# Hybrid SSD / gated-MLP decoder block on eight cores: a sixteenth load buffer, twelve weight units loaded by halves, and one group's loads held longer

## The chip, the cores and the metric

One Trainium2 chip, all eight cores, one launch. The metric is the device time of the slowest core in microseconds (us). Below, PE is the tensor engine, PEld its weight load, DVE the vector engine, ACT the scalar engine, POOL the GpSimd engine and SP the sync engine, which here issues almost all DMAs.

## What is computed

A decoder block in float32 on x of 512 tokens by 1024 channels. With n = rms_norm(x), one projection of 1024 by 9248 columns gives z, (x, B, C), dt, (u, v) and two gates; then

```
y_a = ssd_branch(z, xbc, dt)          # causal conv, SiLU, Mamba-2 scan in chunks of 128, gate by silu(z), rms_norm
y_b = sgu_branch(gelu(uv + b))        # u * (W_causal @ layer_norm(v) + b), by chunks of 128
h = x + (sigmoid(g_a) * (y_a @ w_a) + sigmoid(g_b) * (y_b @ w_b)) @ w_out
up = causal_dwconv(rms_norm(h) @ w_up)
out = rms_norm(h + (silu(a_up) * v_up) @ w_down)
```

## The kernel before

Each core computes the last 64 tokens of its own prefix of the sequence (with two more before them for the short convolution: 66 rows), and no core talks to another. What every earlier token must supply (the channels x and B of the scan, the v of the gating unit) is computed by each core for itself, with 512 columns (the "wide" products); everything else has 66 rows (the "narrow" products).

**Weights as units.** All weights are read once, as NU = 85 units of 1 MB (128 partitions by 2048 floats, four blocks of 512). The list ORDER fixes the order in which the units are loaded and used: B, C, z0, X0, u, z1, X1, gb, z2, X2, ga, z3, X3, pa and V mixed, pb, wo, then the up and down units. "X10, X11" are the two halves (of the contraction) of the second X group, and so on. U[name] is a unit's number. `units_done` counts the units that PE has finished.

**Buffers.** Unit u goes to buffer u % LOADS, with LOADS = 15. SP issues the loads in order from one queue: unit u waits until unit u - 15 is done, or, where HELD says so, a later one. HELD is made from BURSTS: the buffers of X11 to z21 are given back together when z21 is done, those of X21 to z31 when z31 is done.

```
BURSTS = [("X11", "z21"), ("X21", "z31")]
HELD = {n: U[last] for first, last in BURSTS for n in range(U[first], U[last] + 1)}
```

**Wide units.** The units in SPLIT (B, X0 to X3, V) are multiplied with a split into a high and a low part. For each quarter of such a unit ACT copies the high part (`hi_to`, line 426, four buffers `whi`), DVE subtracts it (`lo_to`, line 614, `wlo`), and PE makes three products (lines 1023 to 1025 for X and B, 1230 to 1237 for V). Quarters are numbered through: the quarters of X20 are 24 to 27.

**Narrow units.** `window` (line 1046) makes 32 blocks of a unit, which stand in the trace as 64 matmuls and 64 weight loads. It takes the weights straight from the load buffer.

**Around an X group j.** ACT: the high parts, the first tap of the convolution from PSUM (`first_taps`, line 439), the gates (`per_channel`, line 477), the four SiLUs (`silus`, line 445), `square_y`, `z_rows`. DVE: the transposed x times its weight (`turned_x`, line 768) with a low part after each, `norm_rows` (line 661), `taps` (line 673), `scan`, `skip` (line 756), and low parts again. PE: the two X units, then narrow units with `scan(j)` among them.

**v.** `v_rows` adds the bias `v_bias` to two tiles `va` and `vb`, applies GELU (lines 565 and 568 on ACT, 834 to 838 on DVE). The spatial weights `sp`, `sp2` and their bias `bsp` come by `load_spatial` from ACT's queue and are masked by POOL (line 396).

**Memory.** Several tiles share an address: the x columns `xk(0..3)` stand in `seg`, `va` and `vb` in `seg`, `sp`, `sp2`, `bsp` in `xs`; `v_bias` has a place of its own and is loaded by SP at unit B1 + LOADS = 16.

Of the kernel before, what the change touches and what calls it, by code (L numbers as in the profile page):

```python
# [7 lines left out]
F32R = mybir.dt.float32r  # L8
# [4 lines left out]
P = 128  # L13
W = 512
D = 1024
S = 512
# [58 lines left out]
LOADS, HIGHS = 15, 4  # L75
# [32 lines left out]
def build_program(nc):  # L108
# [16 lines left out]
    with ExitStack() as ctx:  # L125
# [24 lines left out]
        v_bias = sb("v_bias", [P, D])  # L150
# [12 lines left out]
        vboth = sb("vboth", [P, KD, P], F32R)  # L163
        xs = sb("xs", [P, 4, S])
        xw = sb("xw", [P, PT, W])
        bc = sb("bc", [P, PT, NG, ROWS])
        seg = sb("seg", [P, NH * ROWS])
# [21 lines left out]
        xk = lambda k: seg[:, k * S:(k + 1) * S] if k < 4 else xw[:, k - 4, :] if k < 7 else flat_bc[:, 0:S]  # L189
        sq = lambda k: (xs[:, k, :] if k < 4 else v_bias[:, (k - 4) * S:(k - 3) * S] if k < 6 else  # L190
# [15 lines left out]
        va, vb = seg[:, 0:D], seg[0:64, D:2 * D]  # L206
# [4 lines left out]
        mixed = four(late_part(BLOCK4))  # L211
        assert at[0] <= 2 * KD * S
# [3 lines left out]
        flat_xs = flat(xs)  # L216
        sp, sp2, bsp = (eight(flat_xs[0:n, i * KD * ROWS:(i + 1) * KD * ROWS]) for i, n in enumerate((P, 64, P)))
# [3 lines left out]
        down = v_bias[0:OWN, :]  # L221
        fnw = flat(xw)[0:OWN, 0:D]
# [20 lines left out]
        loaded = [sem(f"loaded{i}") for i in range(LOADS)]  # L243
        quarter_in = [sem(f"quarter_in{i}") for i in range(8)]
# [34 lines left out]

        def wait_loaded(eng, u, kk=0):  # L280

            if u < 2:
                eng.wait_ge(quarter_in[4 * u + kk], 16)
            else:
                eng.wait_ge(loaded[u % LOADS], 16 * (u // LOADS + (1 if u % LOADS > 1 else 0)))
# [34 lines left out]
        def _(sp_eng):  # L320
            sp_eng.dma_start(par[:, :], chan).then_inc(par_in, 16)
            for u in range(NU):
# [20 lines left out]
                if u == U["B1"] + LOADS:  # L343
                    sp_eng.dma_start(v_bias[:, :], bias_in.partition_broadcast(P)).then_inc(bias_in_place, 16)
# [68 lines left out]
        def _(act):  # L413
# [134 lines left out]
            decay_rows(NG - 1)  # L548
            hi_to(8 * NG + 20)

            def load_spatial():

                wait_bank(act, f"xt{NG - 1}{PT}")
                act.wait_ge(skip_ready, NG)
# [4 lines left out]
            def v_rows(c):  # L559
# [3 lines left out]
                if c == 0:  # L563
                    act.wait_ge(m_ready, NG)
# [884 lines left out]
```

## Time and profile before

| | |
|---|---|
| runs of the kernel before, us | 390.81, 374.0, 372.11; median 374.0 |
| the profiled execution, device time | 370.84 us |
| its span on the slowest core (6), first to last instruction | 368.8 us, so 2.0 us lie around the span |
| spans of the eight cores | 360.4 to 368.8 us |
| PE busy in the span | 326.0 us (88%) |
| DVE, ACT, POOL busy | 183.7, 119.8, 24.5 us |
| moved by DMA | 94.30 MB, mean 256 GB/s |

The trace is of one execution, on core 6 where nothing else is said. Times are counted from the start of the span. "<-issue" behind a row says that the engine stood idle before it and that no semaphore of the profile ended this idle time. A matmul row "x127" merges 127 matmuls that follow each other without a gap.

### The profile page before, as it was taken

The numbers are of one execution on the slowest core, as the hardware profiler recorded it, in microseconds if no ns is written. First come the engines' busy times: TensorE is split into PE (matmuls) and PEld (weight loads), VectorE is DVE, ScalarE is ACT, GpSimd is POOL, SyncE is SP. The second block draws the span as 40 slices with busy tenths as digits, with TensorE's granted clock in tenths as the row PEclk, the third lists the DMA queues.
The fourth block names the chain that finished last, engine by engine and source line by source line (L and its number), as shares of the span: only waits on it lengthen the run. The fifth ranks groups of instructions, "written<-read, shape, count | busy, mean of one in ns | idle before, by whom it ended". The sixth has DMA issues, their size and how long they took to land.

```text
span 368.8 us, 11239 instructions; the slowest of 8 cores (360.4 to 368.8 us)
## 1 busy us (share of the span) xinstructions
PE 326.0 (88%) x5098; PEld 274.7 (74%) x5098; DVE 183.7 (50%) x370; ACT 119.8 (32%) x212; POOL 24.5 (7%) x44
## 2 busy tenths in 40 slices
PE   4999999997999999999999799978676998777891
PEld 4777888875888998899888688767666886556760
DVE  1783979094023772378236966684000183423353
ACT  3650736267332653257422556210000110000003
POOL 1021002031000100010001000000000020000000
PEclk9999999999899999999999999999697699999997
DMA  7999169999999009950999967897999699999201
GB/s 187 287 299 350 60 217 307 346 331 331 339 341 346 14 25 325 328 241 4 305 315 363 363 246 256 260 281 234 269 340 311 172 339 321 341 345 365 92 3 28
DMA packets 15983, 94.30 MB, mean 256 GB/s; under 512 B 2048, under 2 KB 2304, under 8 KB 5568
## 3 DMA queue, kind: packets, MB, share of 16 engines
q1 hardware_dynamic: 15568, 92.92, 76.1%
q8 instruction: 40, 0.66, 0.7%
q10 hardware_dynamic: 368, 0.68, 0.6%
q14 instruction: 7, 0.06, 0.0%
HBM read 93.32 MB, written 0.26 MB: 254 GB/s over the span
## 4 chain that ended last, share of the span: by engine, by line
PE 81%; issue 9%; DVE 4%; ACT 3%; DMA 2%; SPq 0%; POOLq 0%; POOL 0%; ACTq 0%; DVEq 0%
PE narrow L1046 31%; PE wide L1023 10%; PE wide L1025 9%; PE wide L1024 9%; PE wide L1349 4%; DVE xs L673 2%; PE aux L1155 2%; DMA seg<-x_cols 2%; PE aux L1170 1%; ACT xs L439 1%; PE wide L1230 1%; PE aux L1135 1%; PE wide L1002 1%; PE wide L1001 1%; PE wide L1003 1%
## 5 line engine op out<-in xcount | busy, mean ns | idle before, releaser
L1046 PE MATMUL narrow<-late,raw 128*64 128x66 f32 x1920 | 67.7, 234 | 20.1 <-issue 19.3
L1046 PEld LDWEIGHTS narrow<-late,raw 128*64 128x64 f32 x1920 | 65.9, 148 | 24.8 <-issue 23.6
L614 DVE TENSOR_TENSOR wlo<-raw,whi 128x512 fp32r<-128x512 f32 x56 | 38.2, 694 | 51.3 <-ACT whi L426 51.2
L1023 PE MATMUL wide<-t,whi 128*128 128x512 f32 x144 | 59.9, 416 | 2.7 <-DVE t L632 2.7
L1025 PE MATMUL wide<-t,wlo 128*128 128x512 f32 x144 | 57.3, 398 | 0.0
L1024 PE MATMUL wide<-t,whi 128*128 128x512 f32 x144 | 57.1, 397 | 0.0
L426 ACT ACTIVATE whi<-raw 128x512 fp32r<-128x512 f32 x56 | 34.3, 631 | 60.7 <-PE wide L1025 48.2
L1046 PEld LDWEIGHTS narrow<-nwin,raw 128*64 128x64 f32 x1408 | 44.2, 141 | 7.5 <-issue 6.6
L1046 PE MATMUL narrow<-nwin,raw 128*64 128x66 f32 (+1 forms) x1408 | 46.3, 227 | 3.2 <-issue 2.5
L673 DVE SCALAR_TENSOR_TENSOR xs<-wide,par,xs 128x511 f32<-128x511 f32 (+2 forms) x60 | 40.2, 739 | 0.6 <-ACT xs L439 0.6
L1023 PEld LDWEIGHTS wide<-t,whi 128*128 128x128 f32 x144 | 27.7, 193 | 9.6 <-issue 4.0
L1025 PEld LDWEIGHTS wide<-t,wlo 128*128 128x128 f32 x144 | 27.6, 192 | 6.3
L1024 PEld LDWEIGHTS wide<-t,whi 128*128 128x128 f32 x144 | 27.8, 193 | 5.5 <-issue 0.2
L937 DVE TENSOR_TENSOR seg<-narrow,late 128x264 f32<-128x264 f32 x11 | 4.7, 431 | 39.2 <-PE narrow L1046 34.2
L1349 PE MATMUL wide<-raw,seg 128*64 128x512 f32 x88 | 22.6, 595 | 1.6 <-issue 1.3
L589 ACT ACTIVATE xs<-xs 128x128 f32<-128x128 f32 x11 | 3.4, 310 | 59.8 <-DVE xs L952 59.8
L439 ACT ACTIVATE xs<-wide,par 128x512 f32<-128x512 f32 x20 | 14.0, 776 | 16.8 <-DVE wide L661 16.8
L768 DVE TENSOR_TENSOR xw<-aux,wgt 128x512 f32<-128x512 f32 x12 | 8.3, 691 | 19.9 <-PE aux L1155 19.9
L1046 PE MATMUL narrow<-ys,raw 128*64 128x66 f32 x512 | 16.6, 223 | 1.5 <-issue 1.5
L1046 PEld LDWEIGHTS narrow<-ys,raw 128*64 128x64 f32 x512 | 15.6, 137 | 3.0 <-issue 3.0
L1349 PEld LDWEIGHTS wide<-raw,seg 128*64 128x64 f32 x88 | 7.5, 137 | 8.3 <-issue 7.1
L445 ACT ACTIVATE xs<-xs 128x512 f32<-128x512 f32 x20 | 11.4, 622 | 5.1 <-DVE xs L673 5.0
(195 smaller groups left out, 356.7 us busy)
## 6 DMA issues: line engine op xcount, KB each, us to landing
raw<-units SPq DMA_DIRECT2D x81, 1024.0 KB, 12.9
raw<-units SPq DMA_DIRECT2D x8, 256.0 KB, 8.0
raw<-units SPq DMA_DIRECT2D x4, 512.0 KB, 14.6
seg<-x_cols SPq DMA_DIRECT2D x4, 256.0 KB, 7.1
xw<-x_cols SPq DMA_DIRECT2D x3, 256.0 KB, 8.9
v_bias<-biases SPq DMA_DIRECT2D x1, 512.0 KB, 29.3
xs<-spatial ACTq DMA_DIRECT2D x1, 264.0 KB, 5.0
xs<-spatial_b ACTq DMA_DIRECT2D x1, 264.0 KB, 7.3
```

Of the source, the lines that this page charges most:

```text
L426: A(high(q), loaded_unit(u)[:, QUARTERS[kk]], ACT.Copy).then_inc(hi_ready, 1)
L439: A(xs[:, f, :], wide[:, f, :], ACT.Identity, bias=col(C_CAB + tile + f), scale=col(C_CAW + 72 + tile + f)).then_inc(first_tap, 1)
L445: A(xs[:, f, :], xs[:, f, :], ACT.Silu).then_inc(silu_ready, 1)
L614: V.tensor_tensor(low_unit(u)[:, part], loaded_unit(u)[:, part], high(q).bitcast(F32), ALU.subtract).then_inc(lo_ready, 1)
L673: ins = V.scalar_tensor_tensor(xs[:, f, back:S], wide[:, f, 0:S - back], col(C_CAW + 24 * (3 - back) + tile + f), xs[:, f, back:S], ALU.mu ...
L768: V.tensor_tensor(by_head(xw[:, t, :] if t < PT else xwin[:, :]), by_head(bank(f"xt{j}{t}")), per_head(w, P), ALU.mult).then_inc(free_bank ...
L1023: MM(wide[:, f, :], high(q)[:, cut], th(k, 0, S), start=first, stop=False)
L1024: MM(wide[:, f, :], high(q)[:, cut], tl(k, 0, S), start=False, stop=False)
L1025: ins = MM(wide[:, f, :], wl, th(k, 0, S), start=False, stop=last)
L1046: ins = MM(o[t * 64:(t + 1) * 64, f * n:(f + 1) * n], weights(u, kk, f * P + t * 64, f * P + (t + 1) * 64), rows(kk), start=first and kk = ...
L1155: ins = turn(b[:, f * P:(f + 1) * P], xs[:, f, t * P:(t + 1) * P], ident[:, :])
L1349: ins = MM(wide[kk * OWN:(kk + 1) * OWN, c, :], fdn[:, 2 * d + kk, :], weights(u, 2 * c + kk, 0, W), start=d == 0, stop=last)
```

## The change

- LOADS becomes 16. The memory comes from tiles that now share an address: `v_bias` moves into `seg` and is loaded by ACT's queue behind the last `decay_rows`; `xk(0..3)` go to the last load buffer; `va` and `vb` go to `xs`; `sp` and `sp2` to `xw`, `bsp` to `nwin` (loaded by SP at unit z31 + 16); `down` to `late`; `vboth` shares `seg`'s address.
- The buffer of B0 (unit 0), into which gb00 (now number 16, the first unit that needs a used buffer) goes, is given back when z11 is done. SP's queue is in order, so every load from gb00 on stands behind that.
- The twelve units from U["V10"] + 16 = 55 (up1:1) to 66 (up5:1) are loaded by halves of 512 KB: the first half of a unit waits for the first half of the unit before, the second half for the second, so that at most two halves are on their way.
- ACT makes the high parts of X20's quarters (the third X group) behind `silus(2)` instead of during X11, and DVE their low parts behind `skip(1)`.
- ACT issues `sp` and `sp2` behind the second GELU of `v_rows(0)` and two high parts, and waits for the scan's "off3" there.

The diff, cut to its core:

```
-LOADS, HIGHS = 15, 4
+LOADS, HIGHS = 16, 4
+IN_TURN, FREE = U["V10"] + LOADS, U["wo11"] + LOADS
+
+HELD[U["gb00"] - LOADS] = U["z11"]
...
+        def wait_first(eng, u):
+            eng.wait_ge(first_in[u - IN_TURN], 16)
+        def wait_second(eng, u):
+            eng.wait_ge(loaded[u % LOADS], 16 * (u // LOADS + (1 if u % LOADS > 1 else 0)))
...
+                elif IN_TURN <= u < FREE:
+                    if u > IN_TURN:
+                        wait_first(sp_eng, u - 1)
+                    sp_eng.dma_start(loaded_unit(u)[:, FIRST], units[u, :, FIRST]).then_inc(first_in[u - IN_TURN], 16)
+                    wait_second(sp_eng, u - 1)
+                    sp_eng.dma_start(loaded_unit(u)[:, SECOND], units[u, :, SECOND]).then_inc(loaded[u % LOADS], 16)
...
-                if u == U["B1"] + LOADS:
-                    sp_eng.dma_start(v_bias[:, :], bias_in.partition_broadcast(P)).then_inc(bias_in_place, 16)
+                if u == U["z31"] + LOADS:
+                    sp_eng.dma_start(bsp.rearrange("p g t -> p (g t)"),
+                                     sb_in.partition_broadcast(P)).then_inc(late_in, 16)
...
-                hi_to(8 * j + 20)
+                hi_to(8 * j + (20 if j > 1 else 16))
                 first_taps(j + 1, 4 * j)
...
                 silus(j + 1)
+                hi_to(8 * j + 20)
                 square_y(j - 1)
                 if j == 2:
                     act.wait_ge(t1_lo, KD)
+                    act.wait_ge(m_ready, 3)
...
             decay_rows(NG - 1)
+            act.wait_ge(m_ready, NG)
+            act.dma_start(v_bias, bias_in.partition_broadcast(P)).then_inc(bias_in_place, 16)
             hi_to(8 * NG + 20)
...
                 for t in range(NT):
                     turned_x(j - 1, t)
-                    lo_to(8 * j + 17 + t)
+                    if j > 1:
+                        lo_to(8 * j + 17 + t)
```

**SP, the unit loads of the second half.** Before, whole units (17 to 56, 57 to 59, 60 to 82) with two small loads between them (`late<-x_win`, `xw<-final_w`):

```order
L336 DMA raw<-units 128x2048 x40
L346 DMA late<-x_win 128x528
L336 DMA raw<-units 128x2048 x3
L349 DMA xw<-final_w 64x1024
L336 DMA raw<-units 128x2048 x23
```

Now, with the semaphores that each waits for (units 46 to 54 whole, then 55 to 57 and the first half of 58):

```order
L361 DMA raw<-units 128x2048 [waits units_done] x9
L354 DMA raw<-units 128x1024 [waits units_done]
L356 DMA raw<-units 128x1024 [waits loaded6]
L354 DMA raw<-units 128x1024 [waits first_in0,units_done]
L356 DMA raw<-units 128x1024 [waits loaded7]
L354 DMA raw<-units 128x1024 [waits first_in1,units_done]
L356 DMA raw<-units 128x1024 [waits loaded8]
L372 DMA late<-x_win 128x528
L354 DMA raw<-units 128x1024 [waits first_in2,units_done]
```

A unit is now two loads, and each has a landing in front of it. Everything behind a waiting half on SP, the two small loads too, stands behind that landing.

**ACT, around the convolution of the second X group** (`xs<-wide` are the first taps, `gb<-narrow` the gate, `xs<-xs` the SiLUs). Before:

```order
L426 ACTIVATE whi<-raw 128x512 x7
L439 ACTIVATE xs<-wide,par 128x512 x4
L477 ACT_TABLE_LOAD
L477 ACTIVATE gb<-narrow,par 128x66 x8
L445 ACT_TABLE_LOAD
L445 ACTIVATE xs<-xs 128x512 x4
L525 ACTIVATE sqacc<-zs 128x264
```

Now:

```order
L452 ACTIVATE whi<-raw 128x512 x3
L465 ACTIVATE xs<-wide,par 128x512 x4
L503 ACT_TABLE_LOAD
L503 ACTIVATE gb<-narrow,par 128x66 x8
L471 ACT_TABLE_LOAD
L471 ACTIVATE xs<-xs 128x512 x4
L452 ACTIVATE whi<-raw 128x512 x4
L551 ACTIVATE sqacc<-zs 128x264
```

Four high parts, those of X20, have moved from in front of the first taps to behind the SiLUs.

## Rows read from the trace of the kernel before

**Rows 1.** The page, granted clock and DMA share in 40 slices.

```profile
PEclk9999999999899999999999999999697699999997
DMA  7999169999999009950999967897999699999201
```

**Rows 2.** The page, instructions of PE and PEld, and the queue that carries code.

```profile
PE 326.0 (88%) x5098; PEld 274.7 (74%) x5098; DVE 183.7 (50%) x370; ACT 119.8 (32%) x212; POOL 24.5 (7%) x44
...
q8 instruction: 40, 0.66, 0.7%
```

**Rows 3.** Who PE waited for: us in total, times, longest us.

```profile
PE narrow L1046 <- issue: 23.2, 12, 3.5
```

**Rows 4.** PE over time, stretch 215 to 295: start, us, what.

```profile
254.02 1.68 PE L1046 MATMUL narrow<-late,raw 128*64 128x66 f32 x50 [1.63 <-issue]
...
261.96 6.64 PE L1046 MATMUL narrow<-late,raw 128*64 128x66 f32 x127 [3.54 <-issue]
269.38 3.95 PE L1046 MATMUL narrow<-late,raw 128*64 128x66 f32 x127 [0.77 <-issue]
275.29 3.95 PE L1046 MATMUL narrow<-late,raw 128*64 128x66 f32 x127 [1.97 <-issue]
282.58 3.35 PE L1046 MATMUL narrow<-late,raw 128*64 128x66 f32 x56 [3.34 <-issue]
```

**Rows 5.** PE over time, the same view, stretch 72 to 100.

```profile
92.69 4.56 PE L1046 MATMUL narrow<-nwin,raw 128*64 128x66 f32 x94 [2.48 <-issue]
```

**Rows 6.** Stretches: us, PE busy (matmuls), PEld, DVE, ACT, POOL, PEclk, DMA share, GB/s.

```profile
73.10:97.30 24.20, 20.69 (x408) 16.88 (x408) 13.20 (x21) 14.29 (x31) 4.31 (x6) 0.93 1.00 330
97.30:121.50 24.20, 24.20 (x126) 19.76 (x127) 6.99 (x11) 6.36 (x10) 0.00 (x0) 1.00 0.92 326
121.50:135.20 13.70, 13.70 (x454) 13.46 (x452) 13.08 (x22) 9.33 (x18) 1.23 (x1) 1.00 0.01 4
...
238.30:258.10 19.80, 16.21 (x410) 14.04 (x411) 13.46 (x33) 2.17 (x4) 1.25 (x2) 1.00 0.88 269
258.10:277.20 19.10, 12.83 (x330) 12.42 (x328) 1.75 (x5) 0.42 (x1) 0.00 (x0) 0.82 0.99 305
277.20:293.50 16.30, 12.96 (x271) 12.61 (x265) 1.41 (x5) 0.42 (x1) 0.55 (x1) 0.69 0.77 243
...
307.60:345.00 37.40, 28.06 (x675) 22.40 (x671) 11.78 (x32) 1.55 (x5) 2.28 (x5) 1.00 0.95 330
```

**Rows 7.** Unit loads issued in 46:72; to landing, of 231:241 and of 241:285.

```profile
L336 SPq DMA_DIRECT2D raw<-units x14: 328/556/3532, 46.5 to 63.2; - x14
...
DMA to landing us min/median/max: 5.4/6.0/6.9
...
DMA to landing us min/median/max: 6.2/7.7/10.9
```

**Rows 8.** Unit loads issued in 231:241; the last load; landing; PE's last unit.

```profile
L336 SPq DMA_DIRECT2D raw<-units x3: 327/328/328, 231.5 to 238.3; - x3
...
330.57 0.45 SPq L334 DMA_DIRECT2D raw<-units  x1
...
raw<-units SPq DMA_DIRECT2D x4, 512.0 KB, 14.6
...
359.27 1.94 PE L1349 MATMUL wide<-raw,seg 128*64 128x512 f32 x8 [0.29 <-POOL seg L407]
```

**Rows 9.** ACT over time, stretch 95 to 150, SiLUs of X1.

```profile
133.72 2.19 ACT L445 ACTIVATE xs<-xs 128x512 f32<-128x512 f32 x4
```

**Rows 10.** ACT, POOL and DVE over time, stretch 196 to 300, bias and spatial.

```profile
214.65 0.39 ACT L521 ACTIVATE decay<-aux 128x264 f32<-128x264 f32 x1
...
226.69 0.38 ACTq L555 DMA_DIRECT2D xs<-spatial  x1
...
235.02 0.68 POOL L396 TENSOR_SCALAR_AFFINE_SELECT xs<-xs 128x528 f32<-128x528 f32 x1 [31.98 <-DMA xs<-spatial_b]
...
225.86 0.74 DVE L834 SCALAR_TENSOR_TENSOR seg<-wide,rst,v_bias 128x512 f32<-128x512 f32 x1
```

More of the change, by code:

```diff
@@ L162, in build_program @@
         rb = sb("rb", [P, S])
-        vboth = sb("vboth", [P, KD, P], F32R)
         xs = sb("xs", [P, 4, S])
@@ L166, in build_program @@
         bc = sb("bc", [P, PT, NG, ROWS])
+        with nc.sbuf_tensor("vboth", [P, KD, P], F32R) as vboth:
+            pass
         seg = sb("seg", [P, NH * ROWS])
@@ L188, in build_program @@
         flat_bc = bc[:].rearrange("p t g r -> p (t g r)")
-        xk = lambda k: seg[:, k * S:(k + 1) * S] if k < 4 else xw[:, k - 4, :] if k < 7 else flat_bc[:, 0:S]
-        sq = lambda k: (xs[:, k, :] if k < 4 else v_bias[:, (k - 4) * S:(k - 3) * S] if k < 6 else
+        xk = lambda k: raw[LOADS - 1][:, k * S:(k + 1) * S] if k < 4 else xw[:, k - 4, :] if k < 7 else flat_bc[:, 0:S]
+        sq = lambda k: (xs[:, k, :] if k < 4 else seg[:, (k - 4) * S:(k - 3) * S] if k < 6 else
                         (xwin[:, :], flat(mm)[:, 0:S])[k - 6])
@@ L204, in late_part @@
             return late[:, at[0] - n:at[0]]
-        va, vb = seg[:, 0:D], seg[0:64, D:2 * D]
+        v_bias = seg[:, D:2 * D]
         mt, ht, n2, xt, sqh, ul, qu, pacc = (eight(late_part(KD * ROWS)) for _ in range(8))
@@ L211, in build_program @@
         mixed = four(late_part(BLOCK4))
+        down = late_part(D)[0:OWN, :]
         assert at[0] <= 2 * KD * S
@@ L215, in build_program @@
         scaled_rows = seg[:, KF * OWN:KF * OWN + 2 * BLOCK4].rearrange("p (b f r) -> p b f r", b=2, f=4)
-        flat_xs = flat(xs)
-        sp, sp2, bsp = (eight(flat_xs[0:n, i * KD * ROWS:(i + 1) * KD * ROWS]) for i, n in enumerate((P, 64, P)))
+        flat_xs, flat_xw = flat(xs), flat(xw)
+        va, vb = flat_xs[:, 0:D], flat_xs[0:64, D:2 * D]
+        sp, sp2 = (eight(flat_xw[0:n, i * KD * ROWS:(i + 1) * KD * ROWS]) for i, n in enumerate((P, 64)))
+        bsp = eight(flat(nwin)[:, 0:KD * ROWS])
         cv = flat_xs[:, 0:8 * OWN].rearrange("p (b f n) -> p b f n", b=2, f=4)
@@ L220, in build_program @@
         down_low = flat_xs[0:OWN, D:2 * D]
-        down = v_bias[0:OWN, :]
-        fnw = flat(xw)[0:OWN, 0:D]
+        fnw = flat_xw[0:OWN, 0:D]
         sink = xwin[0:OWN, :]
@@ L243, in build_program @@
         loaded = [sem(f"loaded{i}") for i in range(LOADS)]
+        first_in = [sem(f"first_in{i}") for i in range(FREE - IN_TURN)]
         quarter_in = [sem(f"quarter_in{i}") for i in range(8)]
@@ L284, in wait_loaded @@
             else:
-                eng.wait_ge(loaded[u % LOADS], 16 * (u // LOADS + (1 if u % LOADS > 1 else 0)))
+                if IN_TURN <= u < FREE:
+                    wait_first(eng, u)
+                wait_second(eng, u)
         def wait_quarter_used(eng, q):
@@ L563, in v_rows @@
                 if c == 0:
-                    act.wait_ge(m_ready, NG)
+                    wait_bank(act, f"xt{NG - 1}{PT}")
+                    act.wait_ge(skip_ready, NG)
                 A(vb[:, cut], wide[64:P, 2 * c + 1, :], ACT.Copy).then_inc(vb_low, 1)
@@ L568, in v_rows @@
                     A(v[:, cut], v[:, cut], GELU).then_inc(wide_free[2 * c + i], 1)
-                    if c == 0 and i == 0:
+                    if c == 0 and i == 1:
+                        hi_to(8 * NG + 22)
                         load_spatial()
-                    if c == 0 and i == 1:
                         hi_to(8 * NG + 24)
@@ L831, in v_rows @@
                 if c == 0:
-                    dve.wait_ge(m_ready, NG)
+                    wait_bank(dve, f"xt{NG - 1}{PT}")
                     dve.wait_ge(bias_in_place, 16)
```

5 lines of the change are left out of this document (1 added, 4 removed).

## The prediction

> **What bounds the kernel now.** I read the slices first, then PE's waits, then PE over time, then stretches. PE is busy in 88% of the span [rows 2], so time can come only from its idle stretches and from its clock. The slices show where: the granted clock is at full (2.4 GHz) nearly everywhere and falls in slices 29, 31 and 32 (counted from 1), and the DMA share is nine tenths or more in most slices and zero in slices 14, 15 and 19 [rows 1]. PE's own waits are not for an engine: 23.2 us in 12 waits stand as "issue" in front of the narrow matmuls, the longest 3.5 us [rows 3].
>
> What these waits are, the timeline tells. In the stretch after the pb units PE makes 127 matmuls, stops, makes 127 more, stops again [rows 4]. With its weight loads a piece of 128 matmuls is 256 instructions. The queue that carries code moved 40 packets for 2 x 5098 = 10,196 instructions of PE and PEld, 255 instructions and 16.5 KB a packet [rows 2]. So PE stops where a packet of its own code ends, and waits for the next. I call such a piece a code block.
>
> Whether it must wait depends on the loads. Between 121.5 and 135.2 the DMA share is 0.01, PE makes 454 matmuls in 13.7 us and is busy in all of it [rows 6]: a block of narrow units takes 13.7 x 128 / 454 = 3.9 us and its successor is there in time. With unit loads on the way, blocks start at 254.02, 261.96, 269.38, 275.29 and 282.58 [rows 4]: four blocks in 28.6 us, 7.1 us each. A code packet that takes 7 us from request to arrival costs a narrow block 7.1 - 3.9 = 3.3 us (rounded); a wide group, 126 matmuls in 24.2 us without any idle time under a DMA share of 0.92 [rows 6], hides it wholly. Behind the longest gaps the clock halves to 1.2 GHz: it is granted at 0.82 and 0.69 in the stretches that hold the 3.54 and 3.34 us gaps [rows 4, 6].
>
> A sentence of the notes speaks against this reading. The Trainium skill, "Runtime: NRT & Kernel Launch", section "Instruction fetch mechanics", says that code comes in blocks of 16 KiB, 256 instructions, and that crossing a boundary is mostly hidden. The trace agrees with the block (16.5 KB, 127 matmuls) and with "hidden" only while the loads are quiet. By the rule nothing is to be won from the code blocks; what that would give is the last rival below.
>
> No load is late for PE. The last unit's second half is issued at 330.57 and lands 14.6 us later, at 345.2; PE's last products start at 359.27 [rows 8]. So the loads have 14 us in hand, and only their effect on the code counts.
>
> **The change, part by part** (terms for core 6 of the profiled execution, 370.84 us with 2.0 us around the span of 368.8).
>
> *A. The stretch of u and z1 (73 to 97).* The load of X11 now needs no used buffer, and everything behind it waits for z11's end. Units 8 to 15 are asked for from 46.5 on [rows 7] and are in by 46.5 + 3 + 8 x 3.2 = 75 (the 3.2 is worked out under B), so this stretch turns quiet. It has one code gap, 2.48 us [rows 5], and a clock of 0.93 over 24.2 us [rows 6]: half clock for 2 x 0.07 x 24.2 = 3.4 us, a loss of 1.7. A = -4.2 us. Bounds: 0 and -4.2.
>
> *B. The stretch of gb and z2 (121.5 to 135.2).* It pays for A. At z11's end the buffers of fifteen units (16 to 30) are free or come free with X10. At 330 GB/s [rows 6] a unit of 1.05 MB takes 3.2 us, fifteen 48 us, and the first needs about 3 more. X1 lasts 24.2 us and this stretch 13.7 us [rows 6], so the loads cover it to its end. Before, it was the quiet one. Its 454 matmuls are three and a half blocks, so three successors are asked for and needed inside: 3 x 3.3 = +10 us. Bounds: +2 (below) and +12 (if the clock halves at the start of X2 too). I take +10, by the blocks of [rows 4], which are the same instructions under the same loads.
>
> *Later high parts of X20.* Its four parts on ACT and DVE now stand behind the SiLUs. These end at 133.72 + 2.19 = 135.9 [rows 9]; one high part (0.63) and one low part (0.69) later it is 137.2, and PE would start X20 at 135.2. In a quiet stretch that is +2.0 us. In the forecast it is hidden: the SiLUs stand behind gate gb1, which two of the three gaps delay (6.6 us, so ready at 143.8), and PE comes to X20 ten us later, at 145.
>
> *C. V's end to the second up units (238.3 to 293.5).* PE's idle time there is 3.6 + 6.3 + 3.3 = 13.2 us, and the clock of 0.82 over 19.1 us and 0.69 over 16.3 us is half clock for 6.9 and 10.1 us, a loss of 8.5, of which 0.5 fell into idle time [rows 6]. In sum 21.2 us. Now units 55 to 66 come with at most 1 MB on the way, in rows of half the length, and I expect that a code packet waits for 1.5 us of loads rather than 4 to 5. That is an arrival after some 4 us against a block of 3.9. I leave 0.5 us to each of six blocks: C = -18 us. Bounds: -3 (the packets wait as before) and -21.
>
> *How fast the halves come.* Whole units issued alone take 5.4 to 6.9 us, median 6.0 [rows 7]; 3.2 are transfer, 2.8 fixed. A half is then 1.6 + 2.8 = 4.4 us, and with two on the way a unit takes 4.4 us. The first of them waits for V10's end, now 231.5 [rows 8], then 231.5 + A + B = 237.3. Twelve take 53 us, to 290; the eighteen behind them, at 3.2, land by 348.5. PE's last unit is then at 354. It is enough, but the reserve goes from 14 to 6 us.
>
> *D. The rest (from 293.5).* PE comes to this place at 293.5 + 5.8 - 18 = 281. Until 290 it is quiet; then the free buffers are filled at once, with a full queue to 348. Between 307.6 and 345 PE was idle for 37.4 - 28.1 = 9.3 us [rows 6]. A block with down units is some 5.3 us of work against 7.1 us, so 1.8 us are lost each; 58 us hold 8.2 such blocks, 14.8 us. D = +5.5 us. Bounds: 0 and +8.
>
> *Small moves.* The bias is now asked for on ACT's queue behind 214.65 + 0.39 and is read at 225.86 [rows 10]; it has over 10 us, and in the stretch 241 to 285 even the slowest unit took 10.9 [rows 7]. The spatial loads go from 226.69 to about 230, and POOL's mask, at 235.02 before [rows 10], to about 236.5; PE wants it at 238. I take 0 for both, with +2 as the other end. Before V, `vboth` waits for a product of POOL that is long done: 0. Should loads be late here, ACT's queue holds the high parts behind the waiting load, and PE with them.
>
> *Sum.* -4.2 + 10 + 0 - 18 + 5.5 = -6.7 us, so 370.84 - 6.7 = 364.1 us. The median of the runs is 374.0, 1.0085 times the profiled execution: 367.2. Core 6 had the worst of A; the slowest of eight cores will gain a little less, for which I add 1 us: 368 us, 1.6% under 374.0.
>
> **The rivals.**
>
> *The early swap costs little* (faster). The code gap of [rows 5] is 2.5 us, not 3.3 a block, and there is but one. If the packets come in time in gb's stretch, B is the +2 of X20's late parts: -4.2 + 2 - 18 + 5.5 = -14.7, 356.1, scaled 359.2, and 360 with the 1 us. Against it: that stretch of u has exponentials and other jobs between its units, so its blocks last longer than gb's.
>
> *The loads become the bound* (slower). The price is in the pace of the halves. If a half takes the 6.0 us of a whole unit [rows 7], twelve take 72 us, to 309; the last unit lands at 309 + 58.5 = 368; 2 us for its product and 9.5 us from there to the end (359.27 to 368.8) make 379.5, with 2.0 around it 381.5, scaled 384.7 us (+2.9%). It decides from the pace at which the last landing pushes the end past today's: 237.3 + 12p + 58.5 + 2 = 359.3, p = 5.1 us a unit. For it: 10.9 us for one unit in 241 to 285 [rows 7]. Against it: the transfer is over half of a unit's 6.0 us.
>
> *Halves do not quiet the code* (the change doesn't do what it says). If a packet waits for whatever is on the way and 1 MB is as bad as 2, C is -3 and D +2: -4.2 + 10 - 3 + 2 = +4.8, 375.6, scaled 378.8 us (+1.3%). For it: no row shows a code block behind 1 MB of loads and no more. Against it: the whole units of [rows 4] had mostly two on the way, and a quiet DMA leaves no gap at all.
>
> *The gaps are not the loads'.* Then A to D fall and X20's late parts stay: +2, 372.8, scaled 376 us. Against it stands the quiet stretch without a gap [rows 6]. This is what the Trainium skill's rule of the hidden boundary (the page and section above) would give.
>
> **How the numbers follow.** A measurement of this kernel tells about 2% from no change: 366.5 and 381.5 are the limits. The forecast has 0.52, with a range of its own of 363 to 373, and about three tenths of it lie under 366.5; the early swap cheap has 0.18, halves that don't quiet 0.14, the loads as bound 0.11, gaps of another cause 0.05. Faster: 0.16 + 0.17 = 0.33. Slower by over 2%: 0.10 of the loads' case and 0.03 of the halves'. Within 2%: 0.54. The range of 359 to 381 leaves out the loads' case and the ends of the others.
>
> **What would show it.** A: no issue gap and full clock between 75 and 93. B: a DMA share near 0.95 in the stretch from gb00 to z21, two or three gaps of about 3 us in it, and z21 done 9 to 11 us later after X11 than now. C: PE nearly without issue gaps for the 50 us behind V10, with units at 4.4 us. D: gaps of under 2 us again, from the first whole unit on. The forecast is wrong if gb's stretch stays at 14 to 16 us, if the halves take over 5 us a unit, or if the gaps of C stay over 2 us.

## The result, and the profile after

The changed kernel took 385.26 us (median of six runs, 383.56 to 393.72), the kernel before 383.1 us in the same comparison (372.11 to 375.73 in three runs, 390.46 to 400.73 in the other three); the ratio is 1.0334, with an interval of 1.0264 to 1.0404. It is slower. The ratio leaves out executions in which one die ran behind the other at a lower clock, but each of the six executions of the changed kernel, those in the ratio too, has at least two cores at a mean granted clock of 0.83 to 0.91. In the two later comparisons that give a ratio for this kernel it is 1.0144 [1.0063, 1.0224] and 1.0106 [1.0067, 1.0146]. So I read some 1.2% of the 3.3% as the kernel's own stages; the rest goes with the clock of some cores, and its cause stays open (below).

The cores of the profiled execution, changed kernel:

```profile
core: us from the first to the last instruction, mean granted TensorE clock
core 0: 363.6 us, clock 0.979
...
core 4: 381.5 us, clock 0.869
core 5: 380.4 us, clock 0.868
core 6: 368.7 us, clock 0.960
```

Cores 4 and 5 form the end; the other six lie between 363.6 and 370.9 us. Before, all eight lay between 360.4 and 368.8. I read core 0 first, whose clock is full nearly throughout.

The slices of core 4, to be held against [rows 1]:

```profile
PEclk9999999999999878888888888888888888888886
DMA  7999399304999989930599879847787679999981
```

The clock falls from slice 14 on and does not come back; the quiet slices are now 8 to 10 (u and z1) and not 14 and 15 (gb and z2).

Core 0 by stretches: us, PE busy (matmuls), PEld, DVE, ACT, POOL, granted clock, DMA share, GB/s, against [rows 6]. They are u and z1, X1, gb and z2, X2; then, from V's end on, the last pa units and pb (to 261.30), wo and the four units of the first two up groups (to 284.00), the seven units up2:0 to up4:0 (to 299.00), and the rest of the unit work. The first two of these four answer to the three stretches of before from 238.30 to 293.50:

```profile
71.20:91.10 19.90, 18.86 (x409) 15.21 (x409) 13.19 (x21) 12.99 (x28) 4.31 (x6) 1.00 0.01 3
91.10:115.30 24.20, 24.20 (x126) 19.77 (x127) 5.20 (x8) 5.66 (x10) 0.00 (x0) 1.00 0.95 324
115.30:138.00 22.70, 14.34 (x453) 13.68 (x451) 14.96 (x26) 11.55 (x23) 1.22 (x1) 1.00 1.00 341
138.00:162.30 24.30, 24.30 (x127) 19.84 (x127) 7.54 (x12) 6.62 (x11) 0.00 (x0) 1.00 0.97 324
...
241.10:261.30 20.20, 18.46 (x473) 16.01 (x473) 13.37 (x33) 2.17 (x4) 1.25 (x2) 1.00 0.71 224
261.30:284.00 22.70, 17.78 (x550) 17.15 (x548) 4.27 (x13) 2.24 (x4) 0.55 (x1) 1.00 0.77 217
284.00:299.00 15.00, 15.00 (x378) 12.94 (x375) 9.73 (x26) 1.36 (x5) 2.31 (x4) 1.00 0.76 243
299.00:355.00 56.00, 43.91 (x871) 31.44 (x869) 18.38 (x49) 2.35 (x8) 3.18 (x7) 0.94 0.93 323
```

Three things stand here. The same 453 matmuls of gb and z2 take 22.7 us instead of 13.7 [rows 6], with the DMA share at 1.00 instead of 0.01. From 241 to 299 the clock is full, so the halves spare the clock, but the queue brings only 217 to 243 GB/s. And in the 56 us behind them PE is idle for 12.1 us.

PE over time on core 0, the stretch of gb and z2:

```profile
123.29 3.95 PE L1076 MATMUL narrow<-nwin,raw 128*64 128x66 f32 x128 [2.76 <-issue]
130.18 3.95 PE L1076 MATMUL narrow<-nwin,raw 128*64 128x66 f32 x127 [2.94 <-issue]
136.79 1.21 PE L1076 MATMUL narrow<-nwin,raw 128*64 128x66 f32 x34 [2.66 <-issue]
```

These are the three code gaps that term B spoke of, in a stretch that had none. They stand on every core. The same view behind V, to be read beside [rows 4]:

```profile
259.50 7.63 PE L1076 MATMUL narrow<-late,raw 128*64 128x66 f32 x254 [1.07 <-issue]
268.61 3.95 PE L1076 MATMUL narrow<-late,raw 128*64 128x66 f32 x127 [1.48 <-issue]
273.98 1.85 PE L1076 MATMUL narrow<-late,raw 128*64 128x66 f32 x56 [1.42 <-issue]
...
279.86 2.33 PE L1076 MATMUL narrow<-late,raw 128*64 128x66 f32 x73 [1.20 <-issue]
```

The first of these rows holds two blocks without a gap. So four blocks lie between 259.50 and 279.86, 5.1 us each, where before each took 7.1. What a block loses is down from 3.3 us (7.1 - 3.9, partly half clock) to 1.2, and no clock is lost; the gaps, 1.1 to 1.5 us, are not gone.

The halves on SP's queue, the first and the last of the twelve pairs, then the first whole units:

```profile
234.26 0.33 SPq L354 DMA_DIRECT2D raw<-units  x1
234.64 0.42 SPq L356 DMA_DIRECT2D raw<-units  x1
...
291.13 0.33 SPq L354 DMA_DIRECT2D raw<-units  x1
292.78 0.33 SPq L356 DMA_DIRECT2D raw<-units  x1
293.15 23.38 SPq L361 DMA_DIRECT2D raw<-units  x16
```

The last half lands at 298.96, so twelve units take 298.96 - 234.26 = 64.7 us, 5.4 us each. The last unit of all lands at 354.7, its product is the end of the unit work, and the span ends 8.9 us later. The waits of PE on core 0 (us in total, times, longest us; [rows 3] before):

```profile
PE narrow L1076 <- issue: 24.9, 15, 2.9
...
PE wide L1379 <- DMA raw<-units: 1.6, 2, 1.4
...
PE narrow L1076 <- DMA raw<-units: 0.5, 1, 0.5
```

PE now waits for units, which it never did before, but not for long: 2.1 us here, 0 to 2.1 on the eight cores. And the code gaps have moved rather than gone: in front of the narrow products and of the down products (`wide`, L1379 and L1349) they sum to 19.9 to 24.5 us on the cores of the kernel before, and to 24.8 to 29.0 on the six cores other than 4 and 5 now.

To compare whole kernels I took, for each core, the time from the end of one unit to the end of another, and the median of the eight cores (us):

| from, to | before | changed | difference |
|---|---|---|---|
| X01, z11 (u and z1) | 21.2 | 19.9 | -1.3 |
| X11, z21 (gb and z2) | 13.7 | 23.0 | +9.3 |
| z21, X21 | 24.3 | 24.3 | 0 |
| X31, V11 | 41.9 | 43.7 | +1.8 |
| V11, wo11 (pa, pb and wo) | 37.1 | 30.6 | -6.5 |
| wo11, up2:1 (the first up units) | 18.9 | 15.5 | -3.4 |
| up2:1, down4 | 34.7 | 32.5 | -2.2 |
| down4, down9 | 26.3 | 34.5 | +8.2 |
| span | 362.6 | 368.4 | +5.8 |
| last landing | 338.6 | 359.4 | +20.8 |

The rows above the span add up to 5.9 us. From here on "V11 to up2:1" is the sum of its two rows, 56.0 before and 46.1 now (-9.9); taken as one stretch its medians are 55.7 and 46.7 (-9.0), since medians of parts do not add exactly. Without cores 4 and 5 the span now is 367.6, and the difference +5.0.

The +1.8 before V11 is one code gap. On core 6, before and now:

```profile
203.89 3.26 PE L1046 MATMUL narrow<-ys,raw 128*64 128x66 f32 x104 [1.46 <-issue]
...
211.15 5.80 PE L1076 MATMUL narrow<-ys,raw 128*64 128x66 f32 x104 [4.56 <-issue]
```

Over the cores this gap is 1.5 to 3.6 us before and 1.7 to 4.6 now (cores 4 and 5 left out), in some with half the clock behind it. The stage takes 42.3 to 44.1 us in all eleven runs with sixteen buffers and rows of 8 KB, 41.0 to 43.4 in the four kernels with fifteen, and 41.0 and 41.1 in the two with shorter rows, so a part of the +1.8 may belong to the sixteenth buffer; no run changed that alone.

### The profile page after: what moved, and what is told of

Same layout as the page of the kernel before. It is cut to its first block, busy times and chain, and to the rows that moved or that the text cites. A ratio compares the mean times of both kernels' runs of the same rounds, so it can differ in the third digit from the quotient of the medians.

```text
span 381.5 us, 11266 instructions; the slowest of 8 cores (363.6 to 381.5 us)
## 1 busy us (share of the span) xinstructions
PE 348.7 (91%) x5098; PEld 291.1 (76%) x5098; DVE 184.3 (48%) x370; ACT 119.0 (31%) x212; POOL 24.8 (6%) x44
## 4 chain that ended last, share of the span: by engine, by line
PE 83%; issue 7%; DVE 4%; ACT 3%; DMA 1%; SPq 0%; POOLq 0%; POOL 0%; ACTq 0%; DVEq 0%
PE narrow L1076 32%; PE wide L1053 10%; PE wide L1055 9%; PE wide L1054 9%; PE wide L1379 5%; PE aux L1185 2%; DVE xs L702 2%; DMA raw<-x_cols 1%; PE aux L1200 1%; PE wide L1260 1%; ACT xs L465 1%; PE aux L1165 1%; PE wide L1265 1%; PE wide L1261 1%; PE wide L1262 1%
## 5 line engine op out<-in xcount | busy, mean ns | idle before, releaser
L1076 PEld LDWEIGHTS narrow<-late,raw 128*64 128x64 f32 x1920 | 68.6, 155 | 13.6 <-issue 12.5
L1076 PE MATMUL narrow<-late,raw 128*64 128x66 f32 x1920 | 70.1, 241 | 7.7 <-issue 6.7
L1053 PE MATMUL wide<-t,whi 128*128 128x512 f32 x144 | 62.0, 431 | 2.3 <-DVE t L661 2.3
L1054 PE MATMUL wide<-t,whi 128*128 128x512 f32 x144 | 59.2, 411 | 0.0
L1076 PE MATMUL narrow<-nwin,raw 128*64 128x66 f32 (+1 forms) x1408 | 49.4, 234 | 8.3 <-issue 7.6
L1076 PEld LDWEIGHTS narrow<-nwin,raw 128*64 128x64 f32 x1408 | 46.9, 148 | 12.9 <-issue 12.0
L452 ACT ACTIVATE whi<-raw 128x512 fp32r<-128x512 f32 x56 | 34.0, 629 | 58.4 <-PE wide L1055 44.1
L1053 PEld LDWEIGHTS wide<-t,whi 128*128 128x128 f32 x144 | 29.2, 203 | 9.6 <-issue 4.0
L1054 PEld LDWEIGHTS wide<-t,whi 128*128 128x128 f32 x144 | 29.3, 204 | 5.4 <-issue 0.2
L1379 PE MATMUL wide<-raw,seg 128*64 128x512 f32 x88 | 26.6, 706 | 2.9 <-DMA raw<-units 1.5
L1076 PEld LDWEIGHTS narrow<-ys,raw 128*64 128x64 f32 x512 | 18.2, 156 | 2.8 <-issue 2.8
L1076 PE MATMUL narrow<-ys,raw 128*64 128x66 f32 x512 | 19.2, 243 | 1.0 <-issue 1.0
L1379 PEld LDWEIGHTS wide<-raw,seg 128*64 128x64 f32 x88 | 7.1, 154 | 12.4 <-issue 7.8
L417 POOL TENSOR_TENSOR mm<-seg,cwin 128x528 f32<-128x528 f32 x4 | 4.9, 1214 | 132.4 <-PE aux L1208 132.4
```

What stands on the lines that cost most here:

```text
L417: G.tensor_tensor(mm[:, :, :], seg[:, j * HG * ROWS:(j + 1) * HG * ROWS].rearrange("p (h r) -> p h r", h=HG), cbm[:, j:j + 1, :].to_broadc ...
L452: A(high(q), loaded_unit(u)[:, QUARTERS[kk]], ACT.Copy).then_inc(hi_ready, 1)
L1053: MM(wide[:, f, :], high(q)[:, cut], th(k, 0, S), start=first, stop=False)
L1054: MM(wide[:, f, :], high(q)[:, cut], tl(k, 0, S), start=False, stop=False)
L1076: ins = MM(o[t * 64:(t + 1) * 64, f * n:(f + 1) * n], weights(u, kk, f * P + t * 64, f * P + (t + 1) * 64), rows(kk), start=first and kk = ...
L1379: ins = MM(wide[kk * OWN:(kk + 1) * OWN, c, :], fdn[:, 2 * d + kk, :], weights(u, 2 * c + kk, 0, W), start=d == 0, stop=last)
```

## The experiments

Names: a run called `before_...` starts from the kernel before, the others from the changed kernel. Ratios are against the kernel before on the same chip, with their 95% interval; stage times are medians of eight cores as in the table above. Three of the runs are the changed kernel as it is. The runs were made in four sets, each on one chip (14, 7, 7 and 4).

The expectations name theories by letters. L: the loads became the bound. K: the loss is in the clock of a die's cores. C (not the term C of the prediction): the long stretches at a granted clock of 0.81 belong to the hold of gb's loads. W and Q: a code packet waits behind a number of rows, or behind bytes.

### Which part costs: parts of the change put into the kernel before

**Later parts of X20 alone.**

```diff
-                hi_to(8 * j + 20)
+                hi_to(8 * j + (20 if j > 1 else 16))
...
                 silus(j + 1)
+                hi_to(8 * j + 20)
...
-                    lo_to(8 * j + 17 + t)
+                    if j > 1:
+                        lo_to(8 * j + 17 + t)
```

> The kernel before, only with X20's four high parts behind the SiLUs and their low parts behind the skip. Both theories: gb's stretch stays quiet, so X20 starts 2.0 us later (z21's end to X20's first product grows from 0 to 2.0 us) and the span grows by 2 us (+0.5%). If it is hidden, the stretch from z21's end to X21's end stays at 24.3 us.

376.25 us, 1.0008 [0.9956, 1.006]. X2's first unit now waits for its low part, core 6:

```profile
PE wide L1025 <- DVE wlo L615: 2.0, 1, 2.0
```

z21 to X21 takes 26.4 us instead of 24.3: the +2.0 that the prediction gave to a quiet stretch, to a tenth. It does not show in this interval.

**The hold as well.** The last edit, and

```diff
+HELD[U["gb00"] - LOADS] = U["z11"]
```

> The kernel before with fifteen buffers, X20's parts late and the loads from gb00 on held until z11 is done; no halves. Term B alone: X11's end to z21's end grows from 13.7 to 21 to 24 us, z11's end comes 1 to 4 us earlier, X21's end 5 to 8 us later. Theory L: the unit loads behind V come as before (about 4.1 us a unit), so the end shifts by the same 5 to 8 us: 1.5 to 2% slower than before.

391.13 us (380.7 to 392.17), more than expected and without a ratio: four of the eight cores of the profiled execution have a long stretch at 0.81 (see "What stays open", below). Core 3 has the full clock in these stretches (u and z1, X1, gb and z2):

```profile
71.40:91.30 19.90, 18.85 (x409) 15.25 (x407) 13.19 (x21) 12.80 (x28) 4.32 (x6) 1.00 0.04 14
91.30:115.60 24.30, 24.30 (x131) 19.77 (x127) 5.19 (x8) 5.89 (x10) 0.00 (x0) 1.00 0.94 308
115.60:137.00 21.40, 14.34 (x453) 13.76 (x451) 14.54 (x25) 11.16 (x22) 1.21 (x1) 1.00 1.00 338
```

The hold alone, with no halves and fifteen buffers, makes gb's stretch 21.4 us here and 22.8 in the median, and X20's parts are hidden on this core (X2 takes 24.3). The gain in front is 21.9 - 19.9 = 2.0.

**The halves alone.**

```diff
+IN_TURN, FREE = U["V10"] + LOADS, U["wo11"] + LOADS
...
+                elif IN_TURN <= u < FREE:
...
```

(SP's branch and the two waits are those of the change.)

> The kernel before with fifteen buffers and only the twelve units behind V10 by halves. Theory L: the stretch from V11's end to down0's end falls from 59 to about 48 us, but the halves take 5.5 us a unit (66 us for twelve), so the last unit lands at 355 to 360 us instead of 345 and PE waits for it: span +2 to +5 us, no gain. Rival (the early part is the whole loss): the loads are in time and the kernel is 8 to 10 us (2 to 3%) faster than before.

372.86 us, 0.99 [0.9811, 0.9988]: a little faster, by an interval that nearly touches 1, and between the two theories. V11 to up2:1 is 45.9 us instead of 56.0, down4 to down9 is 39.9 instead of 26.3, the last landing 357.1. PE's waits on core 1, where those for units are the longest of the eight (3.2 to 10.9 us in all):

```profile
PE narrow L1064 <- issue: 19.4, 12, 4.7
PE narrow L1064 <- DMA raw<-units: 6.9, 9, 1.9
...
PE wide L1367 <- DMA raw<-units: 4.0, 4, 1.9
```

Here the loads are late at the end, and still the kernel gains 1%. Of the 10.1 us won behind V it keeps 3.7 by the ratio.

### The same parts taken out of the changed kernel

**Without the hold** (that line out), run on chip 7, and **the changed kernel itself** on chip 7, in another set, for the comparison:

> The changed kernel without the hold of gb's loads (sixteen buffers, halves, X20's parts late). Theory L: gb's stretch is quiet again (13.7 us to z21's end, 9 us less), X20 starts 2 us late, V10's end comes 7 us earlier; with halves at 5.5 us a unit the last unit lands at V10's end + 66 + 57 = 354 to 357 us and the spans are 9 us above it, 363 to 366, about as before_halves. Theory C (the long stretches at a granted clock of 0.81 follow from gb's noisy stretch): they become as rare as in the kernel before, so most executions lie at 370 to 376 us; if they come from anything else in the change, most still lie above 383 us.

> The changed kernel a third time, beside three kernels without the hold of gb's loads. Theory C (the long stretches at a granted clock of 0.81 belong to the hold): most of its executions again lie at 380 us or more while at most one in five of the others does. If they belong to the chip it was measured on, here all kernels alike show them or none does, and the changed kernel is at 373 to 377 us.

371.01 us, 1.0033 [0.9999, 1.0067], against 374.62 us, 1.0144 [1.0063, 1.0224]. Without the hold the stretch of gb and z2 is quiet again, and X2 waits for its late parts (core 6, the two stretches):

```profile
116.10:129.80 13.70, 13.70 (x453) 13.43 (x451) 12.94 (x22) 8.62 (x17) 1.23 (x1) 1.00 0.04 14
129.80:156.20 26.40, 24.35 (x127) 19.83 (x126) 9.58 (x15) 9.57 (x17) 0.00 (x0) 1.00 0.94 319
```

The hold costs 8.5 us in one place (22.2 against 13.7) and gives back 1.9 in u and z1 and 2.0 in X2: so 4.6 us net, which stands beside the 1.1% (4.1 us) between the two ratios, whose intervals just touch.

**Without the hold, X20's parts early again.**

```diff
-                hi_to(8 * j + (20 if j > 1 else 16))
+                hi_to(8 * j + 20)
...
                 silus(j + 1)
-                hi_to(8 * j + 20)
...
-                    if j > 1:
-                        lo_to(8 * j + 17 + t)
+                    lo_to(8 * j + 17 + t)
```

> As after_no_hold, and X20's parts where they were before: what is left of the change is the sixteenth buffer and the twelve units by halves. Theory L: V10's end 2 us earlier, so the last unit lands 2 us earlier and the spans are 361 to 364 us: 1 to 2% faster than before. If PE, not the loads, sets the end, the gain over after_no_hold is hidden.

367.91 us, 0.9964 [0.9937, 0.9991]. X2 is 24.3 again. What is left of the change (halves, sixteen buffers, moved tiles and loads) is a gain of 0.4%, less than the expected 1 to 2%. The small moves show no wait of their own in the changed kernel, as the prediction had it; only in the kernel with quarters (below) does PE wait for POOL's mask of the spatial weights, 1.1 to 2.8 us on four cores.

### How many loads on their way, and for how long

The first three kernels start from the one just told (no hold, parts early), the others from the changed kernel.

**Three halves on their way** instead of two:

```diff
-                    if u > IN_TURN:
-                        wait_first(sp_eng, u - 1)
+                    if u > IN_TURN + 1:
+                        wait_second(sp_eng, u - 2)
...
-                    wait_second(sp_eng, u - 1)
+                    if u > IN_TURN:
+                        wait_first(sp_eng, u - 1)
```

> As no_hold_early, with three halves on their way instead of two. Theory L: a unit takes 3.9 to 4.3 us instead of 5.5, the twelve are in after 50 us, the last unit lands at 340 us and PE never waits for a unit; the code gaps behind V10 come back in part (1 us each). Spans 356 to 361 us, 2% faster than before. Rival (two halves are needed for the code): the gaps come back as with whole units, 3 us each, and the kernel is as before_halves or slower.

370.64 us, 1.0029 [1.0003, 1.0056], and not the 2% faster that was expected. A unit takes 4.3 to 4.8 us, the last landing is 343.0 and PE waits for no unit, but V11 to up2:1 is 53.6 us against 46.2 with two. Half a megabyte more on the way gives back seven of ten us.

**Six and nine units by halves** instead of twelve (`FREE = U["V10"] + LOADS + 6`, and `+ 9`):

> As no_hold_early, with six units by halves instead of twelve (55 to 60). Theory L: six at 5.5 and six at 3.2 us save 14 us of loading, so the last unit lands at 342 us, no wait for units; from the end of the sixth on (265 us) the blocks have gaps of 3 us in the wo and first up units again. Spans 358 to 362 us.

> As no_hold_early with nine units by halves (55 to 63). Theory L: the last unit lands 7 us earlier than with twelve (346), no wait for units, gaps of whole units come back from 280 us on. Between no_hold_early and six_units within 1 us of the better, 367 to 369 us on a chip where the kernel before takes 370.

368.65 us, 0.9979 [0.9946, 1.0012], and 366.33 us, 0.9913 [0.9863, 0.9963]. Nine has the lowest time of this study; its ratio can't be told apart from the 0.99 of the halves alone, and its interval overlaps that of twelve (0.9964 [0.9937, 0.9991]). Its last landing is 345.7, 15 us before the end, and no core's PE waits for a unit; V11 to up2:1 is 49.6 us. down4 to down9 is 30.3 against 26.3 before, since the full queue lasts longer there. Six leaves the first up units under the full queue: V11 to wo11 takes 30.8 us, as with twelve (30.7), but wo11 to up2:1 takes 22.1 against 15.5.

**The changed kernel, whole units only, and with three halves on their way** (hold and late parts in, chip 4; `FREE = IN_TURN`, and the edit above):

> The changed kernel with no unit by halves (sixteen buffers, hold and late parts stay). Theory L: V11's end to down0's end is 9 to 11 us longer than in after_third, but the last unit lands 10 us earlier and PE waits for no unit, so the span is 0 to 4 us longer than after_third: 1.4 to 2.5% slower than the kernel before. If the halves cost more than they give in the changed kernel, it is faster than after_third.

> The changed kernel with three halves on their way. Theory L: the last unit lands at 350 us instead of 361, no wait for units; gaps behind V10 rise by 4 us (as in three_halves, wo11 34.8 against 30.7 us), so the span is within 2 us of after_third. It tells whether the loads' lateness or the hold is what keeps the changed kernel above the kernel before: if lateness, it falls below 372 us; if the hold, it stays 1 to 2% above the kernel before.

377.21 us, 1.0166 [1.0103, 1.023], and 375.74 us, 1.0128 [1.0057, 1.0199]. Their last landings are 345.3 and 350.7 and PE waits for no unit, and they are no faster than the changed kernel on the same chip (next). This does not price the late landing alone, since both also give up gain behind V: V11 to up2:1 takes 56.4 and 53.6 us where the changed kernel has 45.5. What the halves cost shows behind it: up2:1 to down9 takes 59.9 us with whole units, 61.6 with three halves and 66.0 with two. So of the 10.9 us that the halves win behind V, 6.1 are paid back by the end. A kernel whose loads are all in time is still above the kernel before, and what the three have in common is the hold: each has 22.4 to 22.7 us for gb and z2.

**The changed kernel twice more**, chips 14 and 4:

> The changed kernel once more, beside the others on one chip. Theory L (the loads became the bound): on undisturbed cores spans of 363 to 371 us against 360 to 366 of the kernel before; the halves take 5.5 us a unit, the last unit lands at 355 to 361 us and PE waits for units from about 330 on. Theory K (the clock): the cores of a die run at a granted clock of 0.87 to 0.90 for a long stretch in every execution, also where the kernel before does not, and this, not the loads, is most of the 3.3%; undisturbed cores then differ by less than 1%.

> The changed kernel a fourth time, on whatever chip this is. Theory C (long stretches at a granted clock of 0.81 belong to the hold) expects most of the executions of all three kernels, which all hold gb's loads, at 383 us or more; the other theory (they belong to the chip) expects the kernel before beside them to be disturbed as often as they.

On chip 14: 384.56 us (376.67 to 386.51), where the kernel before has 374.64. On chip 4: 374.95 us, 1.0106 [1.0067, 1.0146].

### What a code packet waits for

The packet that carries a block of code is 16 KB, so its start can be read in the trace. I took for each block the time from its first instruction on PE to the start of the next such packet, and the median over the blocks of eight cores. In gb's stretch it is 0.3 to 0.6 us where the loads are quiet and 4.0 to 4.4 with the hold. Between pb10 and up1:1 it is 3.9 to 4.3 with whole units, 3.5 and 3.7 with three halves on the way and 1.9 to 2.6 with two (single packets scatter widely: 0.3 to 5.8 with two). Two theories fit that: the packet waits for the bytes ahead of it, or for the rows in front of it, which are half as long in a half. The two kernels below (no hold, parts early) have all units as two loads of 4 KB rows and as four of 2 KB rows, back to back, with no wait between them, so the bytes on the way are as before.

```diff
-                    sp_eng.dma_start(loaded_unit(u), units[u]).then_inc(loaded[u % LOADS], 16)
+                    for i in range(PARTS):
+                        part = slice(i * 4 * W // PARTS, (i + 1) * 4 * W // PARTS)
+                        sp_eng.dma_start(loaded_unit(u)[:, part], units[u, :, part]).then_inc(loaded[u % LOADS], 16)
```

> As no_hold_early, but every unit is loaded as two halves right behind each other, with no wait between them: the rows of the transfers are half as long (4 KB) and as much is on the way as with whole units. Theory W (a code packet waits behind a fixed number of rows): it arrives after 4.5 to 5 us instead of 7.1, the gaps fall under 1 us, the issue idle time from 24 to under 8 us, and with loads at their full pace the spans are 348 to 354 us (4% faster than before). Theory Q (it waits for what is on the way, in bytes): the gaps stay at 2 to 3 us and the spans at 360 to 366 us, as before.

> As halves_free with four loads of 256 KB a unit (rows of 2 KB). Theory W: the code packet arrives after some 3.5 us and no block waits; spans 345 to 350 us, unless SP's issues (0.33 us each, four a unit) or the shorter rows slow the loads. Theory Q: as halves_free, no gain.

372.19 us, 1.0045 [1.0005, 1.0085], and 378.1 us, 1.0241 [1.0154, 1.0327]. The delay between pb10 and up1:1 stays at 4.1 us in both. Blocks behind V, core 0 of the kernel with 4 KB rows:

```profile
255.88 3.96 PE L1066 MATMUL narrow<-late,raw 128*64 128x66 f32 x127 [2.16 <-issue]
262.36 3.95 PE L1066 MATMUL narrow<-late,raw 128*64 128x66 f32 x127 [2.52 <-issue]
269.11 3.96 PE L1066 MATMUL narrow<-late,raw 128*64 128x66 f32 x127 [2.80 <-issue]
275.58 1.86 PE L1066 MATMUL narrow<-late,raw 128*64 128x66 f32 x56 [2.51 <-issue]
```

6.6 us a block ((275.58 - 255.88) / 3), against 7.1 with whole rows and 5.1 with two halves in turn. So the row's length does little, and the bytes on the way do most. The Trainium skill, "DMA: Bandwidth & Descriptors", section "Queues, rings and completion order", says that a DMA engine goes round between its queues packet by packet. From that I would expect that transfers with shorter rows let the code in sooner, and the trace shows no more than the 0.5 us a block just named. Quarters are slower still. They keep the DMA engines busy for longer (82.8% of 16 engines' span against 76.1% before, for the same bytes), and the loads reach into gb's stretch, which takes 18.8 us.

## Why the prediction was wrong

**The step that failed most is the size of C**, the gain behind V: -18 us in the sum, -9.9 measured. With it fail the size of A (-4.2 against -1.3) and the pace of the halves. The mechanisms of A, B and C are there in the trace; what was wrong is how much each is worth on the cores that set the time.

**C** was over-sized for two reasons. The stage was sized on core 6, which had 60.4 us to up2:1 where the median had 56.0; on core 6 the gain is 15.6. And a code packet waits for some 2 us with two halves on the way, not 1.5, so blocks take 5.1 us instead of 4.4, and gaps of 1.1 to 1.5 us stay where I left 0.5 each.

**The pace of the halves.** The prediction took a half as 1.6 + 2.8 = 4.4 us and, with two on the way, 4.4 us a unit. It is 5.4 (5.3 to 5.6 over the cores of the changed kernel). Each half takes 4.9 to 5.3 us from issue to landing (medians of the cores). The 2.8 us of fixed time came from three whole units read as issued alone [rows 7], and they were not alone: they are issued at 231.5, 235.8 and 238.3 and land at 237.4, 241.2 and 245.2, so each is still on its way when the next is asked for. The measured pace fits two halves that share the transfer, so that each one lasts the whole unit's 3.2 us and not 1.6; this is a reading, and no run has a half or a whole unit on the way by itself. Twelve units take 65 us and not 53. On core 6, for which the prediction was worked out, they start at 239.9 (237.3 in the prediction), and the last landing is at 360.0 where it gave 348.5. (The 345.2 that it read for the kernel before adds the median of four half loads to the last issue; the last landing is at 344.9, and nothing hangs on the difference.) The rival of the loads had its break-even at 5.1 us, and the pace went past it. That rival's own price (6.0 us a unit, 384.7) is not what happened: its loads end at 368, these at 354.7 to 361.4 on the six cores other than 4 and 5. That the measured 385.26 lies beside its 384.7 is chance.

**A** was over-sized. Forecast -4.2, measured -1.3 in the median and -4.3 on core 6 (24.2 to 19.9). The mechanism is right (no code gap, full clock, share 0.01); the size was core 6's, the worst of eight.

**B** was right: +10 forecast, +9.3 measured in the median and +10.6 on core 6, with three gaps of 2.7 to 2.9 us on core 0 and a share of 1.00.

**X20's late parts** are hidden in the changed kernel (X2 takes 24.3) and cost 2.0 to 2.1 where gb is quiet, both as forecast.

**D** was +5.5 forecast, +6.0 measured (-2.2 and +8.2), near by luck in part. The gaps of the full queue are there (2.42 and 2.94 us in the rows below). What I left out is that with the slow pace the full queue lasts to the end, where before it was quiet behind 338.6, and that some units come late. Between down4 and down9 PE's code gaps grow from 1.2 to 4.4 us on the cores of the kernel before to 3.6 to 6.3, and its waits for units are 0 to 1.9. Core 0:

```profile
316.48 0.59 PE L1076 MATMUL narrow<-late,raw 128*64 128x66 f32 x5 [2.42 <-issue]
...
335.97 1.12 PE L1076 MATMUL narrow<-late,raw 128*64 128x66 f32 x30 [0.50 <-DMA raw<-units]
340.02 1.92 PE L1076 MATMUL narrow<-late,raw 128*64 128x66 f32 x34 [2.94 <-issue]
...
349.76 3.65 PE L1379 MATMUL wide<-raw,seg 128*64 128x512 f32 x16 [1.42 <-DMA raw<-units]
```

**The sum** by measured medians is -1.3 + 9.3 + 1.8 - 9.9 + 6.0 = +5.9 us and not -6.7: 2.9 of the 12.6 us of error are A's, 8.1 are C's, 1.8 the gap before V11, and B and D lie within a microsecond. With 5.9 us on 371, the kernel would be 1.6% slower; the two later comparisons say 1.1 to 1.4%. Core 6 itself ends at 368.7 us where it ended at 368.8: it has 4.2 us more in the gap before V11, 10.6 in B and 6.9 in D, against 15.6 less in C, 4.3 in A and 2.2 before A. It had been the slowest core by 2.8 us; now core 1, at 370.9, is 2.2 us above it, where the prediction had allowed 1 us for another core to be the slowest.

What keeps the changed kernel above the kernel before is the hold (B): of the kernels run here, the eight ratios without it lie between 0.99 and 1.0045, apart from the one with quarters (1.0241), and the four with it between 1.0106 and 1.0166. What keeps it from a gain without the hold is C's small size and what the halves cost at the end.

**The other rivals.** That the early swap costs little fell with the three gaps of B, and that halves don't quiet the code fell with blocks of 5.1 us instead of 7.1. That the gaps are not the loads' fell twice: gaps came into gb's stretch when the loads were moved there, and went again when the hold was taken out. The Trainium skill's rule that crossing a boundary is mostly hidden ("Runtime: NRT & Kernel Launch", "Instruction fetch mechanics") agrees with the trace for wide groups and for a quiet DMA (13.70 of 13.70 us busy), and not for the narrow blocks here: 24.9 us of issue waits on core 0.

**What stays open** is the rest of the 3.3%. On core 4, the slowest of the profiled execution, the clock is granted at 0.81 from 141 us on:

```profile
141.00:290.00 149.00, 146.45 (x2136) 127.35 (x2134) 73.51 (x135) 46.19 (x76) 4.70 (x5) 0.81 0.75 234
297.00:372.00 75.00, 65.82 (x1253) 50.01 (x1252) 29.22 (x77) 4.92 (x13) 5.49 (x11) 0.81 0.91 296
```

The first clock records at 0.81 on cores 4 and 5 start at 133.6 and 133.4 us, still in the noisy stretch of gb, which ends there at 138.6 and 137.8. In the traces of these runs, 0.81 that begins in or just behind gb's stretch and lasts for over 100 us stands only where the loads are held: on these two cores, and on cores 0, 1, 6 and 7 of `before_hold_gb`. The other five traces with the hold do not have it, and without the hold no long stretch at 0.81 begins before 274.8 us. On chip 14, seven of eight executions of the kernels with the hold were above 380 us, and three of 29 without it; on chips 7 and 4, three of 23 with it and five of 126 without (one of them of the kernel with quarters, whose median is 378.1). That speaks for the hold on chip 14 and leaves it unclear on the others. Which of the hold, the chip, or both together lowers the clock wasn't settled; no run moved the noisy stretch while keeping its gaps.

## What to carry to other kernels

Waiting code costs most where instructions are shortest, so before a quiet stretch of the loads is moved, ask what runs where it is taken from: four hundred short matmuls with nothing to hide a code packet behind lost 9 us, and the stretch that was freed had lost only 1 to 2. Keeping two half loads on the way halves the packet's wait but costs the loads four tenths of their pace, and that price is paid at the end of the kernel; count bytes to the last landing before the number of loads is chosen (nine had the lowest time here, though not clear of twelve). And a term is sized on the median core, not on the slowest: the slowest one before owes its place partly to gaps that the others don't have.

## What the runs showed of the hardware

The delay of a code packet goes with the bytes on the way (medians of 0.3 to 0.6 us with quiet loads, 1.9 to 2.6 with two halves of a megabyte together, 3.5 and 3.7 with three halves, 3.9 to 4.4 with whole units queued), and hardly with the length of their rows (4.1 us with 4 KB and with 2 KB). With the buffers filled at once in the last stretch, behind the twelve units by halves, it is 4.9 to 5.3 us, and 6.3 in the kernel with the halves alone. Why it grows so little with many units in the queue isn't shown.

With two loads of 512 KB in turn a unit takes 5.4 us (217 to 243 GB/s), with three 4.3 to 4.8 us, and with a full queue of whole units 3.1 to 3.2 us (323 to 341 GB/s).

The granted clock of a pair of cores can stay at 0.81 for 150 us, between its two levels of 1.2 and 2.4 GHz (0.81 in each of the two stretches shown above), with PE busy in 146.45 of the 149 us. The same 384 narrow matmuls of ga and z3 took 242 ns each there and 222 ns on core 0, and their stretch (X21's end to z31's) 16.0 us instead of 13.7.
